# One MoE decoder block: token listing in fp32r, expert bias over 128 partitions, gather ahead of scatter, and a GLU in three VectorE operations

**Profile.** One profiled execution on the slowest core, in us unless ns is written; L12 is line 12 of the kernel. 1 busy time (PEld: TensorE's weight loads), 2 busy tenths in 40 slices (PEclk: granted clock), 3 DMA queues, 4 the chain that ended last, 5 costly groups with the idle time before them and its releaser, 6 DMA issues.

```text
span 1670.8 us, 20828 instructions
## 1 busy us (share of the span) xinstructions
PE 1559.2 (93%) x6960; PEld 1257.9 (75%) x6960; DVE 1425.1 (85%) x1320; ACT 1053.4 (63%) x902; POOL 444.8 (27%) x320
## 2 busy tenths in 40 slices
PE   6796689988999999999999999999999999999786
PEld 5675566866888878888888788888888788888565
DVE  4599995667999999999999999999999999999575
ACT  4234553435777776776777777777777767777544
POOL 0035872011222223322232233222222233221000
PEclk9996557958999999999999999999999999999888
DMA  6121000346899899999999999999998999999551
GB/s 237 51 76 51 1 0 20 147 145 257 346 352 349 330 346 356 343 356 354 357 351 341 343 354 346 353 362 352 355 354 330 349 358 357 351 363 358 207 214 51
DMA packets 93283, 456.37 MB, mean 273 GB/s; under 512 B 13224, under 2 KB 13880, under 8 KB 60408
## 3 DMA queue, kind: packets, MB, share of 16 engines
q1 hardware_dynamic: 83664, 438.19, 69.7%
q0 software_dynamic: 9216, 16.80, 2.6%
q10 hardware_dynamic: 360, 0.86, 0.2%
HBM read 451.60 MB, written 20.97 MB: 283 GB/s over the span
## 4 chain that ended last, share of the span: by engine, by line
PE 81%; DVE 14%; issue 2%; ACT 2%; DMA 1%; SPq 0%; DVEq 0%; ACTq 0%
PE ps L1321 24%; PE ps L1323 23%; PE ps L1325 23%; DVE reg_a L982 3%; PE ps L1613 2%; DVE work L952 2%; PE ps L1571 2%; PE ps L1578 2%; PE ps L1564 2%; DVE m L951 1%; DVE w_lo L865 1%; DVE h L1265 1%; DVE lg L1010 1%; DMA h<-in_x_dram 0%; ACT sq L790 0%
## 5 line engine op out<-in xcount | busy, mean ns | idle before, releaser
L865 DVE TENSOR_TENSOR w_lo<-raw_a,w_hi 128x2048 fp32r<-128x2048 f32 (+1 forms) x268 | 607.9, 2286 | 102.8 <-ACT w_hi L524 102.6
L524 ACT ACTIVATE w_hi<-raw_a 128x2048 fp32r<-128x2048 f32 (+1 forms) x272 | 520.4, 1916 | 197.2 <-PE ps L1325 193.2
L865 DVE TENSOR_TENSOR w_lo<-raw_b,w_hi 128x2048 fp32r<-128x2048 f32 x128 | 290.3, 2286 | 39.7 <-ACT w_hi L524 39.7
L1321 PE MATMUL ps<-w_hi,x_hi 128*128 128x512 f32 x1024 | 291.8, 407 | 2.8 <-DVE w_lo L865 2.8
L524 ACT ACTIVATE w_hi<-raw_b 128x2048 fp32r<-128x2048 f32 x128 | 245.6, 1919 | 66.7 <-PE ps L1325 66.7
L1323 PE MATMUL ps<-w_lo,x_hi 128*128 128x512 f32 x1024 | 280.4, 396 | 0.0
L1325 PE MATMUL ps<-w_hi,x_lo 128*128 128x512 f32 x1024 | 279.9, 395 | 0.0
L480 POOL DMA_INDIRECT y_rows<-y_sb,dsti x32 | 145.9, 4559 | 312.7 <-ACT y_sb L724 312.7
L1323 PEld LDWEIGHTS ps<-w_lo,x_hi 128*128 128x128 f32 x1024 | 193.4, 189 | 45.7
L1325 PEld LDWEIGHTS ps<-w_hi,x_lo 128*128 128x128 f32 x1024 | 193.4, 189 | 45.3
L1321 PEld LDWEIGHTS ps<-w_hi,x_hi 128*128 128x128 f32 x1024 | 184.0, 189 | 49.3 <-issue 11.1
(11 more groups left out here) (224 smaller groups left out, 1934.9 us busy)
## 6 DMA issues: line engine op xcount, KB each, us to landing
raw_a<-in_w_up_dram SPq DMA_DIRECT2D x192, 1024.0 KB, 6.1
raw_b<-in_w_up_dram SPq DMA_DIRECT2D x64, 1024.0 KB, 7.0
raw_b<-in_w_down_dram SPq DMA_DIRECT2D x64, 1024.0 KB, 8.0
raw_a<-in_w_down_dram SPq DMA_DIRECT2D x64, 1024.0 KB, 9.4
raw_a<-in_w_in_dram SPq DMA_DIRECT2D x4, 1024.0 KB, 5.4
raw_a<-in_w_out_dram SPq DMA_DIRECT2D x4, 1024.0 KB, 5.0
y_in<-y_rows SPq DMA_DIRECT2D x4, 1024.0 KB, 5.0
raw_a<-y_rows SPq DMA_DIRECT2D x4, 1024.0 KB, 5.5
```

The source lines that it names most:

```text
L524: nc.scalar.activation(dst[:, 0:width], raw[:, 0:width], ACT.Copy).then_inc(hi_done, 1)
L865: V.tensor_tensor(dst[:, 0:width], raw[:, 0:width], high[:, 0:width].bitcast(F32), ALU.subtract).then_inc(lo_done, 1)
L1321: mm(o, l_hi, r, start=start, stop=False)
```

**Timings so far.**

- median of 3 runs: 1674.2 us (1673.39 to 1675.18)
- profiled execution: its own time, and its span: 1673.0 us, 1670.8 us
- TensorE busy in the span: 1559.2 us (93%)
- VectorE, ScalarE, GpSimd busy: 1425.1, 1053.4, 444.8 us
- chain that ended last: TensorE 81%, VectorE 14%, issue 2%, ScalarE 2%, DMA 1%
- ahead of the expert loop, 0 to 366 us: TensorE busy 291.7 us, granted clock 0.74
- loop, 403 to 1546 us: TensorE busy 1143.0 us, granted clock 1.00
- behind it, 1546 to 1670.8 us: TensorE busy 92.7 us, granted clock 0.86
- bytes moved: 456.37 MB, mean 273 GB/s

**Computes.**

```python
logits = x @ w_router + b_router
top_v, top_e = lax.top_k(logits, 4)
gates = softmax(top_v)
# for each expert e, over the tokens that chose it:
h = x[toks] @ w_up[e] + b_up[e]            # 1024 -> 2048
gt, lin = jnp.split(h, 2, axis=-1)
gt = jnp.minimum(gt, 7.0)
lin = jnp.clip(lin, -7.0, 7.0)
act = gt * sigmoid(1.702 * gt) * (lin + 1.0)
y = (act @ w_down[e] + b_down[e]) * gate   # summed over a token's four experts
```

**Patch.** Five things are changed together. The one-hot matrix and `info` are fp32r, with the gate split in two columns that VectorE adds again; SKIP is 2048. `bup` and `sel` span 128 partitions, of which the upper 64 rows of `bup` are zero, and 1 is added to the linear half of the bias. GpSimd gathers for e+1 before it scatters e-2. The GLU has two clipped reads of PSUM and one multiplication on VectorE, and ScalarE takes the sigmoid from PSUM, unclipped and bounded after; banks 0 to 3 are released after the sigmoid and the product. The gate is applied by ScalarE as it copies the result.

```diff
-        info = sb("info", [P, NT, NE, 3])
+        info = sb("info", [P, NT, NE, 4], F32R)
-            onehot = sb("onehot", [P, NT, BLK], F32, s2)
+            onehot = sb("onehot", [P, NT, BLK], F32R, s2)
-            bup = sb("bup", [64, 2048], F32R, s2)
+            bup = sb("bup", [P, 2048], F32R, s2)
-            sel = sb("sel", [64, P], F32R, s2)
+            sel = sb("sel", [P, P], F32R, s2)
...
+            wait(ptap_done, (TAPS - 1) * len(POOL_J))
+            wait(pv_done, 4 * HEADS)
+            nc.gpsimd.memset(bup[64:P, :].bitcast(F32), 0.0).then_inc(bz_done, 1)
...
+            nc.gpsimd.tensor_scalar(bup_raw[:, D:2 * D], bup_raw[:, D:2 * D], 1.0, None, ALU.add).then_inc(bup_one, 1)
...
-                    nc.gpsimd.tensor_copy(sel[:, :], cst[0:64, bass.ds(EYE + e, 1)].broadcast_to([64, P])).then_inc(sel_in, 1)
+                    nc.gpsimd.tensor_copy(sel[:, :], cst[:, bass.ds(EYE + e, 1)].broadcast_to([P, P])).then_inc(sel_in, 1)
...
                         prep(e + 1, 1 - par)
+                        gather(e + 1, 1 - par)
                     if not (isinstance(e, int) and e < 2):
                         scatter(e - 2, par)
                     if not (isinstance(e, int) and e == NE - 1):
-                        gather(e + 1, 1 - par)
                         selector(e + 1, 1 - par)
...
-                    for d in range(1, DNC):
-                        sp_chunk(UPC + d)
+                    sp_chunk(UPC + 1)
+                    sp_chunk(UPC + 2)
                     sig(e)
+                    sp_chunk(UPC + 3)
...
-                    nc.scalar.activation(y_sb[:, :], ps[:, 4:6, :].rearrange("p a n -> p (a n)"), ACT.Copy).then_inc(y_done, 1)
+                    act.wait_ge(act_done, s0 + e + 1)
+                    nc.scalar.activation(y_sb[:, :], ps[:, 4:6, :].rearrange("p a n -> p (a n)"), ACT.Copy,
+                                         scale=gate_y[:, par, :]).then_inc(y_done, 1)
...
-                    act.wait_ge(gl_done, s0 + e + 1)
-                    nc.scalar.activation(s_sb[:, :], g_sb[:, :], ACT.Sigmoid, scale=ALPHA).then_inc(sig_done, 1)
+                    act.wait_ge(used, up_chunk(base, e, UPC, isinstance(e, int) and e == 0))
...
+                    nc.scalar.activation(s_sb[:, :], ps[:, 0:2, :].rearrange("p a n -> p (a n)"), ACT.Sigmoid,
+                                         scale=ALPHA).then_inc(sig_done, 1)
...
+            link(V.tensor_copy(info[:, :, :, 2], twin[:, :, 0, :]))
...
+            V.tensor_tensor(info[:, :, :, 3], twin[:, :, 0, :], info[:, :, :, 2].bitcast(F32), ALU.subtract).then_inc(info_done, 1)
...
-                    V.tensor_copy(gate[:, par, :], ps[:, 6, 2:3]).then_inc(idx_done, 1)
+                    V.reduce_sum(gate[:, par, :], ps[:, 6, 2:4], AX.X).then_inc(idx_done, 1)
...
-                    V.tensor_scalar(g_sb[:, :], ps[:, 0:2, :].rearrange("p a n -> p (a n)"), LIMIT, None,
-                                    ALU.min).then_inc(gl_done, 1)
-                    V.tensor_scalar(l_sb[:, :], ps[:, 2:4, :].rearrange("p a n -> p (a n)"), -LIMIT, LIMIT,
-                                    ALU.max, ALU.min).then_inc(up_free, 1)
+                    V.tensor_scalar(g_sb[:, :], ps[:, 2:4, :].rearrange("p a n -> p (a n)"), 1.0 - LIMIT, 1.0 + LIMIT,
+                                    ALU.max, ALU.min).then_inc(lin_done, 1)
...
-                    V.scalar_tensor_tensor(out=l_sb[:, :], in0=l_sb[:, :], scalar=1.0, in1=g_sb[:, :],
-                                           op0=ALU.add, op1=ALU.mult).then_inc(gl2_done, 1)
+                    V.tensor_copy(gate_y[:, par, :], gate[:, par, :])
+                    dve.wait_ge(lin_done, s0 + e + 1)
+                    dve.wait_ge(sig_done, s0 + e + 1)
+                    V.scalar_tensor_tensor(out=g_sb[:, :], in0=ps[:, 0:2, :].rearrange("p a n -> p (a n)"), scalar=LIMIT,
+                                           in1=g_sb[:, :], op0=ALU.min, op1=ALU.mult).then_inc(glin_done, 1)
...
-                    V.scalar_tensor_tensor(out=l_sb[:, :], in0=l_sb[:, :], scalar=gate[:, par, :], in1=s_sb[:, :],
-                                           op0=ALU.mult, op1=ALU.mult).then_inc(act_done, 1)
+                    dve.wait_ge(glin_done, s0 + e + 1)
+                    V.scalar_tensor_tensor(out=l_sb[:, :], in0=s_sb[:, :], scalar=SIG_LIMIT, in1=g_sb[:, :],
+                                           op0=ALU.min, op1=ALU.mult).then_inc(act_done, 1)
...
-                        i = mm(ps[:, 6, 0:3], onehot[:, t, :], info[:, t, bass.ds(e, 1), :].rearrange("p o c -> p (o c)"),
+                        i = mm(ps[:, 6, 0:4], onehot[:, t, :], info[:, t, bass.ds(e, 1), :].rearrange("p o c -> p (o c)"),
...
-                    pe.wait_ge(up_free, s0 + e + 1)
+                    if isinstance(e, int) and e == 0 and isinstance(b, int):
+                        pe.wait_ge(up_free, 1)
+                    else:
+                        pe.wait_ge(glin_done, s0 + e)
```

More of the change, by code:

```diff
@@ L1 @@
+import math
 from contextlib import ExitStack
@@ L28 @@
 LIMIT, ALPHA, EPS = 7.0, 1.702, 1e-6
+SIG_LIMIT = 1.0 / (1.0 + math.exp(-ALPHA * LIMIT))
 NEG = -1e30
 TAKEN = -3e38
-SKIP = 4096.0
+SKIP = 2048.0
 BLK = 128
@@ L178, in build @@
             gate = sb("gate", [P, 2, 1], F32, s2)
+            gate_y = sb("gate_y", [P, 2, 1], F32, s2)
         with ExitStack() as s3:
@@ L233, in build @@
         xg_clear, tri_done = sem("xg_clear"), sem("tri_done")
+        info_done, bz_done = sem("info_done"), sem("bz_done")
         tab_done, flag_done = sem("tab_done"), sem("flag_done")
@@ L240, in build @@
         xt_done, xhi_done, xlo_done = sem("xt_done"), sem("xhi_done"), sem("xlo_done")
-        up_free, gl_done, gl2_done, sig_done, act_done = (sem(n) for n in (
-            "up_free", "gl_done", "gl2_done", "sig_done", "act_done"))
+        up_free, lin_done, glin_done, sig_done, act_done, bup_one = (sem(n) for n in (
+            "up_free", "lin_done", "glin_done", "sig_done", "act_done", "bup_one"))
         at_done, athi_done, atlo_done = sem("at_done"), sem("athi_done"), sem("atlo_done")
@@ L438, in _ @@
                     nc.gpsimd.tensor_tensor(acc[:, j, :], acc[:, j, :], prod[m % 2], ALU.add).then_inc(ptap_done, 1)
+            wait(ptap_done, (TAPS - 1) * len(POOL_J))
+            wait(pv_done, 4 * HEADS)
+            nc.gpsimd.memset(bup[64:P, :].bitcast(F32), 0.0).then_inc(bz_done, 1)
+            wait(ptap_done, (TAPS - 1) * len(POOL_J))
+            wait(s_bup, 32)
+            nc.gpsimd.tensor_scalar(bup_raw[:, D:2 * D], bup_raw[:, D:2 * D], 1.0, None, ALU.add).then_inc(bup_one, 1)
             def run(b):
@@ L447, in prep @@
                         wait(rlog_done, 1)
+                        wait(bup_one, 1)
+                        wait(bz_done, 1)
                         nc.gpsimd.memset(xg[:, :], 0.0).then_inc(xg_clear, 1)
@@ L648, in _ @@
             nc.scalar.activation(tri_r[:, :], cst[:, TRI:TRI + 2 * P], ACT.Copy).then_inc(tri_done, 1)
-            act.wait_ge(s_bup, 32)
-            nc.scalar.activation(bup[:, :], bup_raw, ACT.Copy).then_inc(buphi_done, 1)
+            act.wait_ge(bup_one, 1)
+            nc.scalar.activation(bup[0:64, :], bup_raw, ACT.Copy).then_inc(buphi_done, 1)
             act.wait_ge(s_bdn, 32)
@@ L738, in sig @@
                 def sig(e):
-                    act.wait_ge(gl_done, s0 + e + 1)
-                    nc.scalar.activation(s_sb[:, :], g_sb[:, :], ACT.Sigmoid, scale=ALPHA).then_inc(sig_done, 1)
+                    act.wait_ge(used, up_chunk(base, e, UPC, isinstance(e, int) and e == 0))
+                    if not (isinstance(e, int) and e == 0 and isinstance(b, int)):
+                        act.wait_ge(act_done, s0 + e)
+                    nc.scalar.activation(s_sb[:, :], ps[:, 0:2, :].rearrange("p a n -> p (a n)"), ACT.Sigmoid,
+                                         scale=ALPHA).then_inc(sig_done, 1)
                 for u in range(SPLIT):
@@ L1116, in _ @@
             link(V.reciprocal(tot, tot))
-            V.tensor_tensor(info[:, :, :, 2], ex, bc(tot.unsqueeze(2)), ALU.mult)
-            V.tensor_scalar(gt, cum, float(SEQ), -float(SEQ) - SKIP, ALU.mult, ALU.add)
-            V.tensor_scalar(info[:, :, :, 0], bc(cst[:, TOK:TOK + NT].unsqueeze(2)), -SKIP, None, ALU.add)
             V.tensor_tensor(twin[:, :, 0, :], ex, bc(tot.unsqueeze(2)), ALU.mult)
             link(V.tensor_tensor(twin[:, :, 1, :], ex, bc(tot.unsqueeze(2)), ALU.mult))
-            V.tensor_tensor(info[:, :, :, 1], gt, bc(cst[:, TOK:TOK + NT].unsqueeze(2)), ALU.add).then_inc(gates_done, 1)
+            V.tensor_scalar(gt, cum, float(SEQ), -float(SEQ) - SKIP, ALU.mult, ALU.add).then_inc(gates_done, 1)
+            link(V.tensor_copy(info[:, :, :, 2], twin[:, :, 0, :]))
+            V.tensor_scalar(info[:, :, :, 0], bc(cst[:, TOK:TOK + NT].unsqueeze(2)), -SKIP, None, ALU.add)
+            V.tensor_tensor(info[:, :, :, 1], gt, bc(cst[:, TOK:TOK + NT].unsqueeze(2)), ALU.add)
```

(17 more changed lines are left out.)

**Estimate beforehand.** The prediction took TensorE's issued stream to bound the expert loop; from 1674.2 us it took 11.8 for the bias, 12.4 for the listing and 0.3 for the rest, giving 1649.7, say 1650 us, range 1644 to 1662.

**Outcome.** The edit saved 1.8% of the run time.

The new kernel takes 1644.34 us (median of 4 runs, 1639.3 to 1646.24) against 1674.56 us before: a ratio of 0.9816, with a 95% interval of 0.9804 to 0.9827. The forecast was 1650 us, in a range of 1644 to 1662 us; the ratio, put on the 1674.2 us that the forecast started from, gives 1643.4 us, just outside. The direction was the one forecast, and the gain was a quarter larger.

A forecast was written before the change was run, and what follows sets the result against it.

The forecast's parts named there:

- What bounds the loop: Expert loop, 403 to 1546 us: TensorE is never idle, at granted clock 1.00, so the time is what it issues.
- The bias: Bias products of each expert: about 0.38 us lost changing from 128 to 64 partitions and back, 11.8 us in all.
- The listing: Listing of each expert: eight f32 products become four in fp32r, at about 0.10 us each, 12.4 us in all.
- The ends of the loop: Loop start, where TensorE waits for VectorE: some 0.8 us gained; tables before it cost about 0.5 us more; net 0.3.
- the tables: Tables before the expert loop: they cost about 0.5 us more.
- off the path: GLU, gather and scatter: one VectorE pass of 1.2 us less, but VectorE is not the limit; gather and scatter have slack.
- The sum: Whole kernel: 1674.2 - 11.8 - 12.4 - 0.3 = 1649.7, say 1650 us.
- a DMA that would give up part of the gain: DMA would have to move 358 GB/s at a share of 0.95; giving up part keeps the time near 1660 us.

**Why the forecast fell short: its two main mechanisms held, its sum was too small.**

The kernel went from 1674.6 to 1644.3 us (ratio 0.9816), where 1650 us, in a range of 1644 to 1662, had been forecast from 1674.2. The main cause of the measured outcome is that TensorE's stream in the expert loop became shorter by 0.85 us per expert (the pitch, from one expert's bias to the next, went from 37.36 to 36.51 us): 0.40 of it by the bias over 128 partitions, 0.45 by the listing in fp32r. Over the 29 steps from the bias of the third expert to that of the last this is 24.6 of the 27.5 us between the two profiled spans. TensorE was busy for all of that stretch in both kernels, at a granted clock of 1.00, so whatever leaves its stream leaves the time.

*What bounds the loop.* The forecast said TensorE alone. That held between the loop's ends: the new GLU and the new order of gather and scatter, with bias and listing as before, left the pitch at 37.36 us although VectorE had 29 us less to do in 1117, and gained 1.4 us in all.

*The bias.* The forecast had 0.38 us per expert lost around the change from 128 to 64 partitions and back. The mechanism was right: with the bias over 128 partitions alone, the kernel took 1658.3 us against 1673.7, and the two gaps of 0.35 and 0.37 us in the weight loads were gone; with the four bias products alternating between 64 and 128 partitions, four changes cost 0.80 us. The Trainium skill, TensorEngine Tiling (Array Packing), section Key Properties, says that switching the tiling mode drains TensorE. By that rule a gap belongs to each change and not to the product over 64 partitions, and the traces agree, at 0.20 us per change. The size was a little low. The forecast laid the up products' pitch of 0.233 us on the two down products and the four of the bias; in the new kernel these six take 1.36 us, or 0.227 each, and by the rows the loss was 0.41 us.

*The listing.* The forecast had eight passes become four, and 0.10 us saved for each, from 0.81 us between the first listing row and the next. Eight to four was right. The price was the term most mis-sized: with the listing in fp32r alone the pitch fell by 0.45 us, and four fp32r products added to the new kernel cost 0.45 us again, so one is 0.11 us. A group's cost lies in part behind its last row: the four products that follow take 1.01 us, where four elsewhere take 0.93. These 0.08 us are there behind four listing products as behind eight, and the forecast left them out when it divided 0.81 by eight. It had the better price in its own figures: from the start of the eight listing products to the end of the four behind them it read 1.82 us, and (1.82 - 0.93) / 8 = 0.11 us. The Trainium skill, TensorE: Matmul & The Clock Gate, section LDWEIGHTS (loading the stationary operand), gives a load, in ns, as its number of columns divided by 1.2; an estimate from it is 107 ns for 128 columns. The measured cost of a small product, 0.11 us, is near that estimate, but the row of one such load in these traces is 0.19 us long, and by the traces that length stands. That the load is what a small product costs was not shown.

*The ends of the loop.* The forecast gave them a net 0.3 us: 0.8 gained at the start, 0.5 lost in the tables ahead of it. At the start, the up products of the second expert follow its bias after 3.7 us in place of 4.9, with the new GLU alone as in the whole change, while the wait ahead of that bias is 0.1 us longer: 1.1 us gained. The cost of the tables can't be read. The first bias starts at 362.53 us in place of 362.45, but in a second profile of the new kernel at 363.08, and with only the bias products changed at 363.33. What the forecast put at nothing, as off the path, is the end of the loop, where the wait ahead of the last expert's down products fell from 4.35 to 3.15 us: there too TensorE waits for VectorE, so the shorter GLU counts.

*The sum and the range.* The step that failed is the sum. Its most mis-sized term is the listing: 0.40 us per expert where the runs show 0.45, 1.4 us over the 29 steps. The bias adds 0.6 us there (0.40 in place of 0.38). The last expert adds 1.5 us, of which 1.2 are the wait that had been put at nothing. The first two steps with the tables gave 2.8 us, where the forecast's terms come to 1.9. In them the clock rose sooner after the first bias in the new kernel, which is worth 0.8 us. Whether the edit did this is open: over eight profiled executions the granted clock rose from 0.5 to 1.00 between 3.4 and 7.5 us after the first bias, at 6.5 to 7.5 us in the three kernels with the bias over 64 partitions and at 3.4 to 6.1 in the five executions of kernels that have it over 128 or alternate. Behind the loop 1.5 us were lost, by the clock as well: after its last wait, of 2.1 us, the new kernel's products ran at a granted clock of 0.51 for 3.5 us, and the kernel before had 1.00 there. Together that takes the forecast gain of 24.5 us to the 27.5 of the profiles. The medians are 30.2 us apart, and the same two kernels measured again 28.3, so the last 1 to 3 us are between runs and not settled; by that second ratio, 0.9831, the time would be 1645.9 us, inside the range. The range had 12 us above the forecast and 6 below, for a DMA that would give up part of the gain. The DMA did what was forecast (359 GB/s at a share of 0.96, for 358 at 0.95), and gave up nothing: no engine waited for a weight chunk to land in the loop. So the lower end was too near.

**What to carry to other kernels.**

Where TensorE is never idle, cost each small group in its stream by its place: from the row ahead of it to the second row behind it, minus the same stretch without it, since part of the cost shows behind the group. A product over half of the partitions between full ones cost 0.20 us at each change, so fill it with zeros to 128; the listing's products of 3 or 4 columns cost by their number on the engine, 0.11 us each, and in f32 one of the program is two there, so fp32r halves the number. Savings on an engine that is off the path showed only where the pipeline starts and ends. And count the first and last steps of a loop apart: TensorE waits there, its clock varies, and the steady price doesn't hold.

**What the runs showed of the hardware beside that.**

Behind the loop the granted clock varies from kernel to kernel in ways that the edits don't explain. The down products of the last expert, which follow on 3 to 4 us of idle time, had a mean granted clock of 0.80 in the new kernel, 0.79 before, 0.87 with only the bias changed and 1.00 with the bias products alternating between 64 and 128 partitions. The stretch to the end took 107.4 to 111.8 us. In the new kernel these rows show the engine going on at half the pace after a wait, and back (two products take 0.85 us, then 0.47):

```profile
1616.93 0.61 PE L1345 MATMUL ps<-w_hi,z_lo 128*128 128x512 f32 x2
1619.63 1.17 PE L1341 MATMUL ps<-w_hi,z_hi 128*128 128x512 f32 x2 [2.09 <-DVE z_lo L1297]
1620.60 1.05 PE L1343 MATMUL ps<-w_lo,z_hi 128*128 128x512 f32 x2
1621.45 1.05 PE L1345 MATMUL ps<-w_hi,z_lo 128*128 128x512 f32 x2
1622.31 0.99 PE L1341 MATMUL ps<-w_hi,z_hi 128*128 128x512 f32 x2
1623.13 0.63 PE L1343 MATMUL ps<-w_lo,z_hi 128*128 128x512 f32 x2
1623.60 0.63 PE L1345 MATMUL ps<-w_hi,z_lo 128*128 128x512 f32 x2
```

These are the 1.2 GHz level, with a granted clock of 0.51 over the 3.5 us from 1619.63, and the 2.4 GHz level, with 1.00 over the 8.9 us behind them. The kernel before was at 1.00 for the same products, which followed on a wait of 0.54 us in place of 2.09; that is the 1.5 us by which the new kernel is longer behind the loop. Why one execution falls there and another doesn't was not tried; it makes 4 us between kernels that differ by nothing in that stretch, and the runs of the new kernel lie 7 us apart. With the listing issued twice over, two of four runs were 8.7 us longer than the other two.

GpSimd's scatter takes 2.7 us on average in the new kernel, where it took 4.6. The new order with the GLU, and bias and listing as before, has a median of 1.0 us for it, where the new kernel has 2.8, the kernel before 5.2, and bias or listing alone 5.2: so the order or the GLU brings it down, and what brings it up again is open. No other engine waited for it inside the loop.
